# A decoder block on eight cores: the last items of the attention stream and the place of three value projections

## The chip, the cores and the metric

The kernel runs on the 8 NeuronCores of one Trainium2 chip, with the same program on every core and different data. The metric is the device time of the slowest core, in microseconds (us). The engines of a core are named as the profile names them: PE (matmul) with PEld (its weight loads), DVE (vector), ACT (activation), POOL, and SP, which here only issues DMAs.

## The reference

Each batch row passes an RMS norm and one input projection. From it come a gated linear recurrence (HGRN2), a block-sparse attention (MoBA), and two gates. Both branches are projected, gated, summed and projected out; a SwiGLU feed-forward network follows. 4 batches x 4096 tokens x 1024 columns, 8 heads of 128.

```
def reference(x, ...):
    h = rmsnorm(x, attn_norm_g[l])
    hq, hf, hi, hg, aq, ak, av, gl = jnp.split(h @ w_in[l], IN_SPLITS, axis=-1)
    y_hg = hgrn2_mix(hq, hf, hi, hg, lb_all[l], hg_out_norm_g[l]) @ w_branch_hg[l]
    att = moba_attention(rmsnorm(aq), rmsnorm(ak), av, rel_table)   # own block + top 3 past blocks of 256
    y_at = att @ w_branch_attn[l]
    gates = sigmoid(gl)
    x = x + (gates[0] * y_hg + gates[1] * y_at) @ w_out[l]
    h2 = rmsnorm(x, ffn_norm_g[l])
    x = x + (silu(h2 @ w_ffn_gate) * (h2 @ w_ffn_up)) @ w_ffn_down
```

## The kernel before

Two cores share a batch; each sees all 4096 tokens and owns every second block of 256, that is 2048 output tokens in 8 blocks. The program has four parts behind each other: attention and recurrence together (main), the gating of the two branches (merge), the output projection with the second norm (out), and the feed-forward network. Each engine has a program of its own, and semaphores tie them.

**Main** interleaves two streams on every engine. The recurrence is cut into 64 groups (8 heads x 8 groups of 512 tokens). A group's pieces stand at fixed slots `T_...`, 20 slots to a step, and reach over two steps and one slot: group 63 starts in step 63 and its last pieces (`T_KD` 21 to `T_OH` 40) stand in step 64 and at the start of step 65. On PE these are `T_KD` (transposes, L615), `T_A` (L624, L626), `T_SN` (L635), `T_O` (L644, L646) and `T_NS` (L690); between them ACT computes the exponentials `EX` (L811), DVE copies and scales (L970, L974, L1035), updates the state in three links (L984), and POOL makes four scaled states (L1097), for which `T_O` waits.

The attention is a list of items, `ITEMS`. For a head it holds 20 jobs and 72 units. A job projects 512 tokens: K and Q jobs (L479, L485: 8 matmuls of 512 columns) are followed on PE by a column sum (`sums`, L494) that waits for a square on ACT (L749), then by a logarithm and an exponential on ACT (L708, L711) and a scaling on DVE (L851). V jobs (L504: 32 matmuls of 128 columns) need one copy on ACT (L743) and nothing else. A unit pairs a query block with a key block: scores (`qk`, L528 with L532 or L530), an exponential on ACT (L736), a product with the selection mask on DVE (L896 for two units at once, L900 for one), for the newest blocks a product with the bias (L913, L916), and five units later (`PVLAG`) the products with V (`pv`, L559). Query block s_ has 2 s_ + 2 units. `EVAC_AT` places the division of a finished block on DVE (L921, L925), after which SP issues a transposing DMA into `attT` (L1204).

The first `NPRE` jobs of a head come before its units, the other V jobs after the units that `V_AFTER` names. After the first jobs, `gates` (L511) multiplies all queries with the block means, which needs the scaled last Q job; DVE selects the three best blocks; PE transposes the selection (`masks`, L518) in units 3 and 10; DVE copies it (L887); SP writes it to memory (L1188) and reads it back spread over all partitions (`mask_load`, L1198). The first product with a mask is that of units 6 and 7, which DVE reaches in its item of unit 9. Its result is needed by `pv` of unit 6 or 7 in PE's items of units 11 and 12.

`ITEM_AT`, made by `item_table`, says up to which item each engine's attention stream goes after each slot. It spreads the cost of all items (`JOB_COST`, per head 88.2 us) and of the group pieces (`H_COST`, 50.4 us for eight groups) evenly over the slots, so that 1 us of items has 0.57 us of group pieces beside it wherever it stands. The first four steps hold the norm of the input (items n) with the first jobs of head 0.

**Merge** runs 32 iterations `it` of four products with 8 matmuls of 512 columns each: ohgT with w_bh (L1259), attT with w_ba (L1263), the two gates (L1267, L1272). ACT takes a tanh of each gate (L1281, L1283), DVE multiplies (L1289, L1292), POOL adds. Iteration it takes four of the eight PSUM banks, and from it 2 on PE waits for DVE's products of it - 2.

## Time and profile before

| | us |
|---|---|
| three runs | 1916.87, 1919.07, 1976.74 |
| median | 1919.07 |
| the profiled execution, its own time | 1921.37 |
| its span, slowest core (0) | 1919.8 |
| spans of the eight cores | 1910.9 to 1919.8 |

The profiled execution spent 1.6 us outside its span. On core 0 the jobs of head 0 start at 28.3 us, those of head 1 at 227.2 us, those of head 7 at 1019.5 us, and the last unit's scores at 1147.7 us; iteration 0 of the merge starts at 1163.0 us and the output projection at 1385.7 us. A row of a windows view gives the length of the stretch and the busy time of each engine in it; PE's matmuls overlap in the pipeline, so that a stretch with full PE busy is one in which PE never waits, not one at its peak. PEclk is the share of the clock of TensorE that was granted.

### The profile page before, as it was taken

To read this page: it belongs to the slowest core of one execution; us is meant where nothing else is said; L and a number is where in the kernel's file an instruction comes from. 1 tells how busy PE (TensorE), PEld (TensorE's weight loads), DVE (VectorE), ACT (ScalarE), POOL (GpSimd) and SP (SyncE) were. 2 spreads that over 40 slices of the span, in tenths; PEclk is the share of its full clock that TensorE was granted. 3 is DMA by queue.
4 is the path that set the end of the run, shared out by engine and by line. 5 is a ranking of instruction groups with operands and counts; after the bars stand their busy time and mean duration, and the time that the engine had idled before them with its cause. 6 is when DMAs were issued, how large, how long until landed. Compare 5 with 4: busy or idle time off the path is not lost.

```text
span 1919.8 us, 44365 instructions; the slowest of 8 cores (1910.9 to 1919.8 us)
## 1 busy us (share of the span) xinstructions
PE 1764.3 (92%) x14815; PEld 1121.8 (58%) x14976; DVE 1089.5 (57%) x2412; ACT 1014.1 (53%) x1996; POOL 441.3 (23%) x662
## 2 busy tenths in 40 slices
PE   4768999989989999999899898999998999999999
PEld 3437867768678677686686773444444444444444
DVE  3677877778778687786776881221254334443111
ACT  5767878778788787787787781111143111111000
POOL 3432223223223223122222232233221111110000
PEclk9889999999999999999999998999999999999999
DMA  9553315225135034143131244233194874330332
GB/s 243 156 108 64 64 18 83 40 34 91 16 56 82 17 63 62 23 67 50 39 74 28 53 76 77 35 45 44 30 267 120 105 92 45 35 33 12 113 112 104
DMA packets 174011, 138.02 MB, mean 72 GB/s; under 512 B 105856, under 2 KB 146912, under 8 KB 173792
## 3 DMA queue, kind: packets, MB, share of 16 engines
q1 hardware_dynamic: 94320, 92.70, 20.8%
q0 software_dynamic: 79472, 42.48, 17.5%
q8 instruction: 128, 2.10, 0.5%
q14 instruction: 91, 0.75, 0.1%
HBM read 152.19 MB, written 17.02 MB: 88 GB/s over the span
## 4 chain that ended last, share of the span: by engine, by line
PE 71%; DVE 9%; issue 8%; ACT 7%; POOL 3%; DMA 2%; DVEq 0%; ACTq 0%; SPq 0%; POOLq 0%; another core or an unknown queue 0%
PE ps L1443 8%; PE ps L1462 8%; PE ps L1438 8%; PE ps L479 5%; PE ps L504 4%; PE ps L606 4%; PE ps L559 4%; PE ps L660 4%; PE ps L1259 3%; PE ps L1263 3%; PE ps L1272 3%; PE ps L1267 3%; PE ps L485 2%; PE ps L684 2%; PE ps L675 2%
## 5 line engine op out<-in xcount | busy, mean ns | idle before, releaser
L736 ACT ACTIVATE arena<-ps 128x512 bf16<-128x512 f32 (+1 forms) x560 | 306.4, 593 | 47.1 <-PE ps L532 41.8
L559 PE MATMUL ps<-arena 128*128 128x129 bf16 x2240 | 220.1, 222 | 17.5 <-DVE arena L896 15.0
L559 PEld LDWEIGHTS ps<-arena 128*128 128x128 bf16 x2240 | 169.5, 99 | 41.4 <-issue 26.8
L1472 ACT ACTIVATE arena<-ps 128x512 f32<-128x512 f32 x88 | 52.4, 597 | 247.7 <-PE ps L1438 247.7
L896 DVE TENSOR_TENSOR arena<-arena 128x1024 bf16<-128x1024 bf16 x216 | 164.1, 761 | 32.2 <-ACT arena L736 28.7
L528 PE MATMUL ps<-arena 128*128 128x256 bf16 x576 | 157.2, 274 | 13.8 <-ACT arena L736 7.2
L1438 PE MATMUL ps<-hT,arena 128*128 128x512 bf16 x692 | 165.9, 380 | 4.0 <-DVE ohgT L1483 3.3
L1097 POOL TENSOR_SCALAR arena<-arena 128x128 bf16<-128x128 f32 x256 | 109.9, 447 | 247.9 <-DVE arena L984 217.2
L1443 PE MATMUL ps<-hT,arena 128*128 128x512 bf16 x688 | 165.8, 381 | 0.8
L1102 POOL TENSOR_TENSOR arena<-arena 128x512 f32<-128x512 f32 x64 | 96.1, 1502 | 249.8 <-DVE arena L1003 246.9
L1479 DVE SCALAR_TENSOR_TENSOR arena<-arena,ps 128x512 f32<-128x512 f32 x88 | 60.5, 688 | 153.5 <-ACT arena L1472 153.5
L606 PE MATMUL ps<-hT,arena 128*128 128x512 bf16 x466 | 137.1, 393 | 4.9 <-ACT hT L718 1.4
L532 PE MATMUL ps<-arena 128*128 128x256 bf16 x512 | 140.5, 274 | 0.0
L660 PE MATMUL ps<-arena,hT 128*128 128x128 bf16 x2048 | 139.0, 219 | 0.7 <-issue 0.3
L504 PE MATMUL ps<-arena,hT 128*128 128x128 bf16 x2048 | 125.8, 220 | 0.3
L660 PEld LDWEIGHTS ps<-arena,hT 128*128 128x128 bf16 x2048 | 122.9, 98 | 4.9 <-issue 0.3
L479 PE MATMUL ps<-hT,arena 128*128 128x512 bf16 x491 | 120.3, 387 | 3.1 <-ACT hT L718 1.4
L504 PEld LDWEIGHTS ps<-arena,hT 128*128 128x128 bf16 x2048 | 118.9, 98 | 2.8 <-issue 0.4
L1438 PEld LDWEIGHTS ps<-hT,arena 128*128 128x128 bf16 x704 | 68.8, 98 | 86.1 <-issue 4.0
L1443 PEld LDWEIGHTS ps<-hT,arena 128*128 128x128 bf16 x704 | 69.2, 98 | 84.1 <-issue 1.9
L1289 DVE SCALAR_TENSOR_TENSOR arena<-arena,ps 128x512 f32<-128x512 f32 x32 | 22.0, 688 | 153.0 <-ACT arena L1281 153.0
L851 DVE SCALAR_TENSOR_TENSOR arena<-ps,arena 128x512 bf16<-128x512 f32 x96 | 71.7, 747 | 61.5 <-ACT arena L711 61.3
(186 smaller groups left out, 3426.8 us busy)
## 6 DMA issues: line engine op xcount, KB each, us to landing
arena<-mask_d SPq DMA_DIRECT2D x216, 128.0 KB, 4.1
arena<-w_in POOLq DMA_DIRECT2D x72, 256.0 KB, 6.8
attT<-x_seq SPq DMA_DIRECT2D x16, 512.0 KB, 7.2
ohgT<-x_seq SPq DMA_DIRECT2D x16, 512.0 KB, 8.5
hT<-x_seq SPq DMA_DIRECT2D x16, 512.0 KB, 10.6
out<-hT SPq DMA_DIRECT2D x16, 512.0 KB, 8.7
hT<-out SPq DMA_DIRECT2D x32, 256.0 KB, 2.7
out<-hT SPq DMA_DIRECT2D x32, 256.0 KB, 2.0
```

The costliest lines, as they stand in the source:

```text
L479: mm = pe.matmul(PS[bank][:], Wk[:, kt, :], hT[:, kt, i * 512:(i + 1) * 512], start=(kt == 0), stop=(kt == 7))
L504: mm = pe.matmul(PS[bank][:, i * 128:(i + 1) * 128], hT[:, kt, t0:t0 + 128], Wv[:, kt, :], start=(kt == 0), stop=(kt == 7))
L528: pe.matmul(PS[bank][:, 0:256], ka, QT[:, q0:q0 + 256], start=True, stop=True)
L532: mm = pe.matmul(PS[bank][:, 256:512], kb, QT[:, q0:q0 + 256], start=True, stop=True)
L559: mm = pe.matmul(O[:, qi * 130:qi * 130 + 129], P[:, c:c + 128], Vaug[:, 2 * n + r_, 0:129], start=(n == 0 and r_ == 0 and qi == 0), stop= ...
L606: mm = pe.matmul(PS[5][:], Wf[:, kt, :], hT[:, kt, G * 512:(G + 1) * 512], start=(kt == 0), stop=(kt == 7))
L660: mm = pe.matmul(PS[5][:, i * 128:(i + 1) * 128], hT[:, kt, t0:t0 + 128], Wi[:, kt, :], start=(kt == 0), stop=(kt == 7))
L736: act.activation(out=PT[u % 6][:, 0:w], in_=PS[RB[("u", u)]][:, 0:w], func=AF.Exp).then_inc(S["a_exp"], 1)
L896: dve.tensor_tensor(out=P, in0=P, in1=mk.unsqueeze(2).broadcast_to([128, 2, 2, 256]), op=ALU.mult).then_inc(S["a_mul"], 1)
L1438: mm = pe.matmul(PS[b0][:], Wg5[p][:, kt, :], h2T[:, kt, cols], start=(kt == 0), stop=(kt == 7))
L1443: mm = pe.matmul(PS[b0 + 1][:], Wu5[p][:, kt, :], h2T[:, kt, cols], start=(kt == 0), stop=(kt == 7))
L1462: mm = pe.matmul(PS[it % 4][:], aT(ft)[:, tt * 128:(tt + 1) * 128], Wd5[ch][:, ft, :], start=(ft == 0), stop=(ft == NFT - 1))
```

## The change

Two edits to the list of items, and what they need elsewhere.

The V job of tokens 512 to 1023 stands after the first Q job instead of after the last, and those of blocks 3 and 4 stand before the units instead of after units 8 and 22. A head's jobs are now K0 V0 K1 Q0 V1 K2 K3 Q1 K4 K5 Q2 K6 K7 Q3 V2 V3 V4, and three V jobs are left between units, after units 36, 48 and 62.

Four items m0 to m3 follow the last unit of head 7. They hold iteration 0 of the merge, in the order gate 1, gate 0, bh, ba, and behind the first three of them `pv` of units 67 to 71, which stood after the loop. The pieces of DVE's last block (mask, bias, division) stand in the same items. The items are spread over 12 slots more, so that the last of them stand in slots 0 to 12 of step 64, beside the last pieces of group 63. `pe_merge` starts at iteration 1, in the order ba, bh, gate 0, gate 1, and waits in its first iterations only for the blocks that it reads. ACT now waits for all of attT and ohgT where PE did.

```
-            ("k", 6), ("k", 7), ("q", 3), ("v", 1), ("v", 2), ("v", 3), ("v", 4), ("v", 5), ("v", 6), ("v", 7)]
-    NPRE = 15
-    V_AFTER = {8: 15, 22: 16, 36: 17, 48: 18, 62: 19}
+            ("q", 2), ("k", 6), ("k", 7), ("q", 3), ("v", 2), ("v", 3), ("v", 4), ("v", 5), ("v", 6), ("v", 7)]
+    NPRE = 17
+    V_AFTER = {36: 17, 48: 18, 62: 19}
...
+    ITEMS += [(7, "m", i_) for i_ in range(4)]
...
+        slots += T_RS - NSLOT
...
+    M0 = {"bh": RB[("m", 2)], "ba": RB[("m", 3)], "g0": RB[("m", 1)], "g1": 3}
...
+            elif kind == "m":
+                merge_first(x)
+                for ui in ((67, 68), (69, 70), (71,), ())[x]:
+                    pv(7, ui)
...
-        for ui in range(72 - PVLAG, 72):
-            pv(7, ui)
...
+            elif kind == "m":
+                if x == 0:
+                    mask_mul(7, 70)
+                    bias_mul(7, 70)
+                elif x == 1:
+                    bias_mul(7, 71)
+                elif x == 3:
+                    evac(63)
...
     def pe_merge(pe):
-        for b in range(2):
-            pe.wait_ge(S[f"a_att{b}"], 512)
-        pe.wait_ge(S["h_oh"], 64)
-        for it in range(32):
+        for it in range(1, 32):
...
+            if it < 4:
+                for b in range(2):
+                    pe.wait_ge(S[f"a_att{b}"], 16 * (29 + g))
...
     def act_merge(act):
+        for b in range(2):
+            act.wait_ge(S[f"a_att{b}"], 512)
+        act.wait_ge(S["h_oh"], 64)
```

At the end of main, PE's program before has the pieces of group 63 behind each other (L635, then L644 to L646, then L690), then the last 19 matmuls of `pv` (L559), then the merge from iteration 0:

```order
L635 MATMUL ps<-arena 128x128 x4
L644 MATMUL ps<-arena 128x64 x2
L646 MATMUL ps<-arena 128x128
L644 MATMUL ps<-arena 128x64 x2
L646 MATMUL ps<-arena 128x128
L690 MATMUL ps<-arena,ones_bf 128x256
L559 MATMUL ps<-arena 128x129 x19
L1259 MATMUL ps<-ohgT,arena 128x512 x8
L1263 MATMUL ps<-attT,arena 128x512 x8
L1267 MATMUL ps<-hT,arena 128x512 x8
L1272 MATMUL ps<-hT,arena 128x512 x8
```

At the same place of PE's program now (L684 and L686 are `T_O`, L730 is `T_NS`, L571 is `pv`, L581, L587, L592 and L598 are gate 1, gate 0, bh and ba of iteration 0; L1305 is the first product of iteration 1):

```order
L686 MATMUL ps<-arena 128x128
L684 MATMUL ps<-arena 128x64 x2
L686 MATMUL ps<-arena 128x128
L581 MATMUL ps<-hT,arena 128x512 x8
L571 MATMUL ps<-arena 128x129 x8
L730 MATMUL ps<-arena,ones_bf 128x256
L587 MATMUL ps<-hT,arena 128x512 x8
L571 MATMUL ps<-arena 128x129 x8
L592 MATMUL ps<-ohgT,arena 128x512 x8
L571 MATMUL ps<-arena 128x129 x3
L598 MATMUL ps<-attT,arena 128x512 x8
L1305 MATMUL ps<-attT,arena 128x512 x8
```

The gates now stand between the last pieces of group 63, the transposed attention is read last, and five units (not in this piece) stand further up between the pieces for `T_KD`, `T_A` and `T_O`.

PE in head 4, from unit 8 to the start of unit 9, before (L528, L532 scores, L559 `pv`, L504 the V job, L675 and L644 pieces of a group):

```order
L528 MATMUL ps<-arena 128x256
L532 MATMUL ps<-arena 128x256
L559 MATMUL ps<-arena 128x129 x4
L504 MATMUL ps<-arena,hT 128x128 x32
L528 MATMUL ps<-arena 128x256
L532 MATMUL ps<-arena 128x256
L559 MATMUL ps<-arena 128x129 x4
L675 MATMUL ps<-hT,arena 128x256 x4
L644 MATMUL ps<-arena 128x64 x2
```

PE from unit 8 to unit 10 of head 4 now (L540, L544, L571 as L528, L532, L559 before; L700 a piece of a group, L530 the second transpose of the selection):

```order
L540 MATMUL ps<-arena 128x256
L544 MATMUL ps<-arena 128x256
L571 MATMUL ps<-arena 128x129 x4
L700 MATMUL ps<-arena,hT 128x128 x16
L540 MATMUL ps<-arena 128x256
L544 MATMUL ps<-arena 128x256
L571 MATMUL ps<-arena 128x129 x4
L540 MATMUL ps<-arena 128x256
L544 MATMUL ps<-arena 128x256
L571 MATMUL ps<-arena 128x129 x3
L530 MATMUL ps<-ident,arena 16x128 x8
```

No V job stands between units 8 and 9 any more.

PE in head 4 from the first V job behind the last Q job to `gates` (L511) before, with L494 the column sum of that Q job and the others pieces of a group:

```order
L504 MATMUL ps<-arena,hT 128x128 x32
L494 MATMUL ps<-arena,ones_bf 128x512
L644 MATMUL ps<-arena 128x64 x2
L646 MATMUL ps<-arena 128x128
L644 MATMUL ps<-arena 128x64 x2
L646 MATMUL ps<-arena 128x128
L675 MATMUL ps<-hT,arena 128x256 x4
L684 MATMUL ps<-hT,arena 128x256 x8
L690 MATMUL ps<-arena,ones_bf 128x256
L504 MATMUL ps<-arena,hT 128x128 x32
L511 MATMUL ps<-arena 128x16 x16
```

The same place now, from the Q job itself, with L497 the Q job, L516 the V jobs, L506 the column sums (of K7, then of the Q job), L700 a piece of a group and L523 `gates`:

```order
L497 MATMUL ps<-hT,arena 128x512 x8
L506 MATMUL ps<-arena,ones_bf 128x512
L700 MATMUL ps<-arena,hT 128x128 x32
L516 MATMUL ps<-arena,hT 128x128 x32
L506 MATMUL ps<-arena,ones_bf 128x512
L516 MATMUL ps<-arena,hT 128x128 x64
L523 MATMUL ps<-arena 128x16 x16
```

Between the column sum of the last Q job (L494 above, the second L506 here) and `gates` stood one V job with a few pieces of a group; now two V jobs stand there.

## Rows read from the trace of the kernel before

**Rows 1.** The page's span and its busy time of each engine:
```profile
span 1919.8 us, 44365 instructions; the slowest of 8 cores (1910.9 to 1919.8 us)
...
PE 1764.3 (92%) x14815; PEld 1121.8 (58%) x14976; DVE 1089.5 (57%) x2412; ACT 1014.1 (53%) x1996; POOL 441.3 (23%) x662
```

**Rows 2.** Windows: from the last unit's scores to iteration 1, and iteration 1:
```profile
1147.90:1171.52 23.62, 13.01 (x76) 7.04 (x76) 5.83 (x14) 4.96 (x9) 3.31 (x7) 0.71 0.67 110
1171.52:1178.43 6.91, 6.91 (x33) 3.14 (x32) 1.97 (x3) 1.33 (x3) 1.26 (x1) 1.00 1.06 186
```

**Rows 3.** The chain that ended last: start, us, what:
```profile
1134.53 0.22 PE ps L615 x4
...
1138.81 1.79 PE ps L504 x32
...
1142.58 0.11 PE ps L690
...
1145.37 0.11 PE ps L528
1145.48 0.11 PE ps L532
1145.59 0.23 PE ps L559 x4
...
1150.84 0.19 PE ps L624
...
1153.71 0.27 PE ps L644 x2
...
1158.08 0.93 PE ps L559 x7
...
1159.97 2.33 DMA attT<-arena
...
1163.03 3.19 PE ps L1259 x7
...
1168.07 1.73 PE ps L1267 x8
```

**Rows 4.** Timeline of POOL, ACT and DVE there; brackets: idle before, releaser:
```profile
1137.35 1.91 POOL L1097 TENSOR_SCALAR arena<-arena 128x128 bf16<-128x128 f32 x4
...
1152.16 1.41 POOL L1097 TENSOR_SCALAR arena<-arena 128x128 bf16<-128x128 f32 x4 [4.04 <-DVE arena L984]
...
1169.88 1.28 ACT L1281 ACT_TABLE_LOAD   x1 [13.54 <-PE ps L1267]
...
1172.49 0.68 DVE L1292 SCALAR_TENSOR_TENSOR arena<-arena,ps 128x512 f32<-128x512 f32 x1
```

**Rows 5.** PE's and DVE's waits from 150 to 1148 us: total, times, longest:
```profile
PE ps L559 <- DVE arena L896: 14.2, 21, 1.1
...
PE ps L511 <- DVE arena L851: 6.8, 6, 1.6
...
PE ps L624 <- DVE arena L970: 3.3, 8, 0.9
PE ps L615 <- ACT arena L811: 3.1, 10, 0.5
...
DVE arena L896 <- DMA arena<-mask_d: 2.3, 2, 1.3
```

**Rows 6.** Timeline of DVE and SP at head 4's first mask:
```profile
676.69 0.40 DVE L887 COPY arena<-ps 16x512 bf16<-16x512 bf16 x1
...
678.81 2.25 SPq L1198 DMA_DIRECT2D arena<-mask_d  x5
...
683.03 0.69 DVE L896 TENSOR_TENSOR arena<-arena 128x1024 bf16<-128x1024 bf16 x1 [1.04 <-DMA arena<-mask_d]
```

**Rows 7.** Windows of head 4: its jobs, units 0 to 36, units 23 to 36:
```profile
624.18:672.83 48.65, 46.66 (x434) 30.49 (x437) 33.94 (x81) 36.12 (x75) 11.15 (x19) 1.00 0.09 16
672.83:712.45 39.62, 36.07 (x451) 29.76 (x452) 33.91 (x94) 32.78 (x67) 7.84 (x13) 1.00 0.36 63
...
697.31:712.45 15.14, 14.46 (x191) 12.50 (x190) 13.46 (x32) 12.96 (x27) 3.66 (x6) 1.00 0.42 64
```

**Rows 8.** PE's waits from 60 to 145 us, in the norm's steps:
```profile
PE ps L494 <- ACT arena L749: 13.7, 4, 5.2
```

**Rows 9.** Timeline of PE and ACT there, behind job K6 of head 0:
```profile
127.16 0.59 PE L494 MATMUL ps<-arena,ones_bf 128*128 128x512 bf16 x1 [4.53 <-ACT arena L749]
...
127.90 0.60 ACT L708 ACTIVATE arena<-ps 128x512 f32<-128x512 f32 x1 [0.99 <-PE ps L494]
128.59 0.63 ACT L711 ACTIVATE arena<-arena 128x512 f32<-128x512 f32 x1
```

**Rows 10.** The page's DMA issues: count, size of each, us to landing:
```profile
arena<-w_in POOLq DMA_DIRECT2D x72, 256.0 KB, 6.8
```

More of the change, by code:

```diff
@@ L401, in build_program @@
                 users.append(("mt", 2 * h_ + MASK_TR[x_]))
+        elif kind == "m":
+            if x_ >= 1:
+                users.append(("m", x_))
         else:
@@ L411, in build_program, with merge_bank @@
         seen[RB[u_]] = u_
+    M0 = {"bh": RB[("m", 2)], "ba": RB[("m", 3)], "g0": RB[("m", 1)], "g1": 3}
+    def merge_bank(it, part):
+        if it == 0:
+            return M0[part]
+        return 4 * (it % 2) + ("bh", "ba", "g0", "g1").index(part)
     class Stream:
@@ L562, in pv, with merge_first @@
                 mm.then_inc(S["a_pv"], 1)
+        def merge_first(i):
+            if i == 0:
+                pe.wait_ge(S["a_tm"], 63)
+                pe.wait_ge(S["g1_in0"], 16)
+                for kt in range(8):
+                    pe.matmul(ps2(M0["g1"]), W4["g1"][0][:, kt, :], own512(kt, 0), start=(kt == 0), stop=(kt == 7))
+                return
+            bank = ring("m", i)
+            if i == 1:
+                pe.wait_ge(S["g0_in0"], 16)
+                for kt in range(8):
+                    pe.matmul(ps2(bank), W4["g0"][0][:, kt, :], own512(kt, 0), start=(kt == 0), stop=(kt == 7))
+            elif i == 2:
+                pe.wait_ge(S["bh_in0"], 16)
+                pe.wait_ge(S["h_oh"], 58)
+                for kt in range(8):
+                    pe.matmul(PS[bank][:], W4["bh"][0][:, kt, :], ohgT[:, kt, 0:512], start=(kt == 0), stop=(kt == 7))
+            else:
+                pe.wait_ge(S["ba_in0"], 16)
+                for b in range(2):
+                    pe.wait_ge(S[f"a_att{b}"], 16 * 29)
+                for kt in range(8):
+                    mm = pe.matmul(PS[bank][:], W4["ba"][0][:, kt, :], attT[:, kt, 0:512], start=(kt == 0),
+                                   stop=(kt == 7))
+                mm.then_inc(S["m_mm"], 2)
         pe.wait_ge(S["const"], 5)
@@ L737, in act_attn @@
                                    func=AF.Exp).then_inc(S["a_exp"], 1)
-            else:
+            elif kind != "m":
                 bank = RB[(kind, 20 * h + x)]
@@ L955, in dve_attn @@
             yield
-        mask_mul(7, 70)
-        bias_mul(7, 70)
-        bias_mul(7, 71)
-        evac(63)
     def dve_step(dve, j, s_):
@@ L1228, in sp_main @@
                 continue
-            if kind == "n":
+            if kind in ("n", "m"):
                 continue
@@ L1246, in pe_merge @@
     def pe_merge(pe):
-        for b in range(2):
-            pe.wait_ge(S[f"a_att{b}"], 512)
-        pe.wait_ge(S["h_oh"], 64)
-        for it in range(32):
+        for it in range(1, 32):
             ct, g = it // 4, it % 4
-            p, b0 = ct % 2, 4 * (it % 2)
+            p = ct % 2
             cols = slice(g * 512, (g + 1) * 512)
-            if it >= 2:
+            if it == 1:
+                pe.wait_ge(S["h_vt"], 64)
+            elif it >= 2:
                 pe.wait_ge(S["m_mb"], it - 1)
             if g == 0:
+                pe.wait_ge(S[f"ba_in{p}"], 16 * (ct // 2 + 1))
+            if it < 4:
+                for b in range(2):
+                    pe.wait_ge(S[f"a_att{b}"], 16 * (29 + g))
+            for kt in range(8):
+                pe.matmul(PS[merge_bank(it, "ba")][:], W4["ba"][p][:, kt, :], attT[:, kt, cols], start=(kt == 0),
+                          stop=(kt == 7))
+            if g == 0:
                 pe.wait_ge(S[f"bh_in{p}"], 16 * (ct // 2 + 1))
+            if it == 1:
+                pe.wait_ge(S["a_tm"], 64)
+            if it < 4:
+                pe.wait_ge(S["h_oh"], 58 + 2 * g)
             for kt in range(8):
-                pe.matmul(PS[b0][:], W4["bh"][p][:, kt, :], ohgT[:, kt, cols], start=(kt == 0), stop=(kt == 7))
-            if g == 0:
-                pe.wait_ge(S[f"ba_in{p}"], 16 * (ct // 2 + 1))
-            for kt in range(8):
-                pe.matmul(PS[b0 + 1][:], W4["ba"][p][:, kt, :], attT[:, kt, cols], start=(kt == 0), stop=(kt == 7))
+                pe.matmul(PS[merge_bank(it, "bh")][:], W4["bh"][p][:, kt, :], ohgT[:, kt, cols], start=(kt == 0),
+                          stop=(kt == 7))
             if g == 0:
                 pe.wait_ge(S[f"g0_in{p}"], 16 * (ct // 2 + 1))
+            if it == 1:
+                pe.wait_ge(S["h_S"], 192)
             for kt in range(8):
-                mm = pe.matmul(ps2(b0 + 2), W4["g0"][p][:, kt, :], own512(kt, g), start=(kt == 0), stop=(kt == 7))
+                mm = pe.matmul(ps2(merge_bank(it, "g0")), W4["g0"][p][:, kt, :], own512(kt, g), start=(kt == 0),
+                               stop=(kt == 7))
             mm.then_inc(S["m_mm"], 1)
@@ L1270, in pe_merge @@
                 pe.wait_ge(S[f"g1_in{p}"], 16 * (ct // 2 + 1))
+            if it == 1:
+                pe.wait_ge(S["h_m1"], 64)
             for kt in range(8):
-                mm = pe.matmul(ps2(b0 + 3), W4["g1"][p][:, kt, :], own512(kt, g), start=(kt == 0), stop=(kt == 7))
+                mm = pe.matmul(ps2(merge_bank(it, "g1")), W4["g1"][p][:, kt, :], own512(kt, g), start=(kt == 0),
+                               stop=(kt == 7))
             mm.then_inc(S["m_mm"], 1)
     def act_merge(act):
+        for b in range(2):
+            act.wait_ge(S[f"a_att{b}"], 512)
+        act.wait_ge(S["h_oh"], 64)
         for it in range(32):
-            q, b0 = it % 2, 4 * (it % 2)
+            q = it % 2
             act.wait_ge(S["m_mm"], 2 * it + 1)
```

15 lines of the change are left out of this document (8 added, 7 removed).

## The prediction

> **What bounds the kernel now.** I read the page first. PE is busy for 92% of the span, DVE for 57%, ACT for 53% [rows 1]: the kernel goes at PE's pace, and what can be won are places where PE waits. Next come the windows along the span, which show whether such places are spread or gathered. In main PE waits a little everywhere; in the merge, from iteration 1 on, it never does (6.91 us busy of 6.91, at the full clock) [rows 2]. Between the two lies one large hole, from the scores of the last unit to iteration 1: 23.62 us in which PE is busy for 13.01 and its clock is granted at 0.71 on average, so that part of it ran at 1.2 GHz [rows 2]; iteration 0's first product took 3.19 us for seven of its matmuls where 1.73 is usual for eight [rows 3]. The chain of waits says what the hole is: the last group's pieces one behind the other on PE, DVE, POOL and ACT, then the last `pv`, the division, and a transposing DMA of 2.33 us, which iteration 0 waits for [rows 3]. That chain is what edit one is laid over. Last I read the table of waits inside main and three windows of one head, because edit two takes V jobs from one place of all eight heads and puts them in another.
>
> **The seam (edit one).** First what PE has to do there. Iteration 0 costs 6.9 us at full clock (as iteration 1 does) [rows 2]. The last `pv`, 23 matmuls (19 in the piece of the order, 4 beside unit 71) at 0.23 us for four, cost 1.3 us [rows 3]. The last group's five pieces cost about 0.9 us: 0.22 us for four transposes in the step before, about as much for each of three others, and 0.11 for L690 [rows 3]. That is 9.1 us, so 14.5 of the 23.62 us are lost. This is the ceiling of edit one.
>
> What stays lost now? The group's chain is not shorter; it only has other work beside it. From `T_A` to `T_O` it takes 2.9 us (1150.84 to 1153.71) [rows 3]. Units 69 to 71 stand in it, 0.45 us each by the rows of one unit (0.11, 0.11, 0.23) [rows 3], with 0.2 us of state matmuls: some 1.5 us of cover, and 1.3 us of wait. Before `T_KD` and `T_A` PE will wait as it does in main, 0.3 us for the exponentials and 0.4 us for DVE's copy (3.1 us in 10 and 3.3 us in 8 waits) [rows 5]. `T_NS` costs nothing: gate 1 of iteration 0, 1.73 us [rows 3], hides ACT's square before it. The products with the masks of the last units can each hold PE as they do in main (14.2 us in 21 waits, 0.7 each) [rows 5]; I count two, 1.4 us. Sum 3.4 us, so the seam gives back 14.5 - 3.4 = 11.1, say 11 us. The bounds: 13 if DVE and POOL keep PE supplied, 8 if the chain from `T_KD` to `T_O` is hardly covered.
>
> The transposing DMA must be off the path for this. Behind the last `pv` (end 1159.0) it took until 1162.3 for attT to land [rows 3], then a table load of 1.28 us on ACT and the tanhs and products up to the end of DVE's second product, 1169.88 to 1173.17 [rows 4]: 3.3 + 3.3 = 6.6 us until iteration 2 may start. Behind the last `pv` PE has the ba product (1.73) and iteration 1 (6.9): 8.6 us. So 2.0 us are to spare, and the wait that moved from PE to ACT costs nothing. Behind ACT's wait only its tanhs are queued, and for these DVE and then PE wait, which is in the sum.
>
> One rule speaks a little against it. POOL's four scaled states took 1.91 us in the step before, beside DVE's mask products, and 1.41 us in the hole, where DVE was idle [rows 4]. The Trainium skill (SBUF — State Buffer, Who interferes with whom) says that a DVE instruction with two inputs in SBUF and a POOL instruction that reads SBUF exclude each other, since they share a read port. The trace agrees with that direction: with mask products beside them, the states would take 0.5 us more and the seam would give 10.5 us instead of 11.
>
> **Behind the last Q job.** `gates` waits 6.8 us in 6 heads for the scaling of the last Q job [rows 5]. A second V job, 1.79 us [rows 3], now stands in that latency, more than the longest single wait of 1.6 us [rows 5]. Gain 6.8 us; bounds 0 (the time is lost at the next wait, since DVE's selection follows from `gates`) and 6.8.
>
> **Units without V jobs.** Two V jobs leave units 0 to 36 of each head. With each, 1.79 us of PE time goes and, by the planner's ratio of 0.57, 1.0 us of group pieces. PE's own work is only moved. But a V job gives DVE nothing to do, and here two things lean on that.
>
> First the mask. In head 4 the selection was copied until 677.1, the spreading DMA was issued at 678.81 and its data ended a wait of DVE of 1.04 us at 683.03 [rows 6]. There are two such waits in the whole trace, 2.3 us together [rows 5]; in the other heads the DMA was just in time. The V job behind unit 8 was its cover. Now DVE arrives 2.8 us earlier and waits up to that much. PE needs the product in unit 11 or 12; in the three units that follow unit 9 it has 1.4 us of units and some group pieces, so part of the wait reaches it.
>
> Second DVE's load. Units 0 to 36 of head 4 took 39.62 us, DVE busy 33.91, or 86% [rows 7]. Without the V jobs and their share of the groups the stretch has 39.62 - 2 x 2.8 = 34.0 us; DVE's work falls by no more than the 2.0 us of group time, to 31.9: 94%. In units 23 to 36, at 89% (13.46 of 15.14) [rows 7], PE already waited for DVE. So some waits grow. Lower bound 0: these jobs only ever gave DVE time. Upper bound: all of what the V jobs covered returns, 2 x 1.79 = 3.6 us a head. I take 1 us a head, near the lower end, because DVE's work still fits into the stretch; over 8 heads 8 us lost. The jobs' own stretch (PE busy 46.66 of 48.65) [rows 7] takes two V jobs more without harm: ACT is at 74% and DVE at 70% there.
>
> **The norm's steps.** PE waits 13.7 us in 4 times for a square on ACT behind K and Q jobs [rows 8]. The first four steps now hold V1 in place of K6, and behind K6 PE waited 4.53 us [rows 9]. ACT is the late one, and a V job spares it a logarithm and an exponential, 1.2 us [rows 9]. K6 comes later instead, where it costs ACT the same. I take 2 us of gain; bounds 4.5 of gain and 2 of loss, since every later job of head 0 stands at another place among the norm's items.
>
> POOL now waits for the last Q job one item earlier in its program, and ACT's two bias exponentials stand one item earlier; both engines have time in that stretch, so I put them at nothing; without that cover, one POOL piece late would cost PE some 0.4 us a head.
>
> **The sum.** 11 + 6.8 - 8 + 2 = 11.8, say 12 us less than the profiled execution's own 1921.4, that is 1909.4. That execution lay 2.3 us over the median of the runs shown, 1919.1, so a median of **1907 us** is forecast.
>
> **The rivals.**
> (a) Units keep pace. DVE catches up in pieces that I count as lost, and K6's wait goes whole: 11 + 6.8 + 4.5 = 22 us, 1897. For it: DVE's work still fits. Against it: 94%.
> (b) The V jobs were the units' cover, and the kernel gets slower. All 3.6 us come back as waits of PE for DVE's mask products, 8 x 3.6 = 28.6 us, against 11 + 6.8 + 2 = 19.8 of gains: 9 us slower, 1928. It decides from 19.8 / 8 = 2.5 us a head. For it: the late mask and 14.2 us of such waits [rows 5]. Against it: `pv` runs five units behind the scores, so DVE has some 2 us of delay free.
> (c) The seam's wait is moved, not hidden. If DVE divides the last block over 2.0 us late (it has masks, biases and the last group's pieces in the same slots), iteration 2 waits instead of iteration 0, and with a chain hardly covered the seam gives about 6: 1912.
> (d) The edit does not do what it says: gate 0's weights are fetched by POOL in unit 64, now behind two other fetches, and hold iteration 0 as the DMA of attT did. Such a fetch takes 6.8 us to land [rows 10]; from unit 64 to gate 0 PE has eight units (3.6), gate 1 with its `pv` (2.2) and the waits above (2.0), 7.8 us, so only a queue behind the other two would do it. The seam then gives about 2: 1916.
>
> **How the numbers follow.** The forecast 0.55, (a) 0.18, (b) 0.10, (c) 0.12, (d) 0.05. Its own bounds by the terms reach from 13 + 6.8 - 0 + 4.5 = 24 us of gain (1895) to a loss at all the worst ends at once. A range of 1894 to 1918 holds the forecast, (c), (d) and nearly all of (a), and leaves out (b) and the worst sums. A change of 2%, 38 us, is about what a measurement of this kernel can tell from none. No case reaches it: the whole hole, all of `gates` and K6's wait make 14.5 + 6.8 + 4.5 = 26. So faster by over 2% 0.02, within 2% 0.96, slower by over 2% 0.02.
>
> **What the profile of the changed kernel would show.** Iteration 0's products between the last group's pieces, no stretch of half clock at the seam, and 10 to 13 us from the last unit's scores to iteration 1 instead of 23.6. No wait of `gates` for the scaling. Waits of DVE for the mask's DMA in most heads, 1 to 3 us each, and more waits of PE for mask products before unit 36. Fewer waits behind K and Q jobs before 145 us. I am wrong if units 0 to 36 take more than 2.5 us a head beyond what the two V jobs took away, or if iteration 2 waits for a product of iteration 0.

## The result, and the profile after

The changed kernel takes 1910.46 us in the median of 7 runs, the kernel before 1920.11 us beside it. The ratio is 0.9936, with a 95% interval of 0.9921 to 0.9951: between 9.4 and 15.2 us less, 12 in the middle. The forecast was 12 us less, 1907 us, in a range of 1894 to 1918. Medians here hold runs in which one die ran at a lowered clock and ratios leave these out, so that the two need not agree to the last microsecond. The profiled execution took 1905.71 us; its page (span, then busy time by engine) answers to [rows 1]:

```profile
span 1904.2 us, 44383 instructions; the slowest of 8 cores (1896.2 to 1904.2 us)
...
PE 1756.0 (92%) x14813; PEld 1113.9 (58%) x14976; DVE 1091.1 (57%) x2412; ACT 1014.3 (53%) x1996; POOL 441.2 (23%) x662
```

The work of no engine has changed much; the time went out of PE's waits and its half clock. Where, a table of stretches says. Each number is the mean over the eight cores of one profiled execution, in us, cut at the starts of PE's first K0, of units 0, 37 and 63 and of the first product behind the merge. "Seam" reaches from unit 63 of head 7 through the merge. "Half clock" is the part of a stretch by which PE's matmuls ran longer than at full clock, because the 1.2 GHz level was granted. Where a "lost time" of PE is named below, it is the time between the starts of two matmuls beyond the first one's own time at the granted clock, summed over heads 1 to 7 and averaged over the cores in the same way.

| | head 0 | jobs, heads 1-7 | units 0-36 | units 37-62 | units 63-71, heads 1-6 | heads 1-7, sum | seam | rest | all |
|---|---|---|---|---|---|---|---|---|---|
| before | 225.3 | 341.6 | 313.4 | 203.2 | 54.6 | 912.8 | 243.9 | 532.5 | 1914.6 |
| after | 222.7 | 376.2 | 281.7 | 204.3 | 51.3 | 913.5 | 232.2 | 531.9 | 1900.3 |
| half clock, before | 16.8 | | | | | 4.7 | 2.9 | 3.5 | 27.9 |
| half clock, after | 12.8 | | | | | 2.2 | 0.6 | 2.4 | 18.0 |

The seam gave 11.7 us, head 0 gave 2.6, and the seven heads as a whole gave nothing. Two things stand behind these numbers. 37 matmuls of the recurrence, 2.3 us at full clock, that stood behind unit 63 of head 7 now stand ahead of it, since the items fall behind the group pieces; like for like the seam gave 9.4 us and the seven heads 1.6. And 9.9 of the 14.3 us in the last column are half clock. Windows of the seam (stretch, length, then PE and the other engines busy; the third number from the end is the granted clock) answer to [rows 2]:

```profile
1144.16:1156.89 12.73, 10.70 (x68) 5.81 (x67) 3.04 (x9) 2.27 (x6) 2.68 (x5) 0.87 0.54 81
1146.72:1150.07 3.35, 3.35 (x17) 1.50 (x17) 0.00 (x0) 0.38 (x1) 0.00 (x0) 0.61 0.89 156
1156.89:1163.80 6.91, 6.90 (x32) 3.13 (x32) 1.98 (x3) 2.96 (x4) 2.69 (x3) 1.00 0.60 103
```

From the last unit's scores to iteration 1 it is now 12.73 us, where it was 23.62 [rows 2]. The chain of the same stretch (start, us, what) answers to [rows 3]:

```profile
1144.16 0.33 POOL arena L1141
...
1144.51 2.08 POOL arena L1141 x3
...
1146.72 0.22 PE ps L684 x2
...
1147.12 2.95 PE ps L581 x8
1150.06 0.87 PE ps L571 x8
...
1151.08 1.73 PE ps L587 x8
...
1153.31 1.67 PE ps L592 x7
...
1155.16 1.73 PE ps L598 x8
1156.89 1.73 PE ps L1305 x8
```

L581, L587, L592 and L598 are iteration 0 (gate 1, gate 0, bh, ba), with the last `pv` (L571) between them. PE has one hole left: it waits until 1146.72 for POOL's four scaled states. These took 2.42 us, where they took 1.41 in the idle hole before and 1.91 beside DVE [rows 4]. Behind that wait gate 1 needs 2.95 us for its eight matmuls, and the clock granted in that stretch is 0.61: part of it ran at the 1.2 GHz level. On five of the eight cores of this execution gate 1 kept the full clock.

The waits from 150 to 1144 us (total, times, longest) answer to [rows 5], L571 to its L559, L664 and L655 to its L624 and L615. L715 is the group's first product that waits for the state update, and L540 the scores, which wait for the copy of a selection because they take its PSUM bank. Below them stand the two waits at the seam:

```profile
PE ps L571 <- DVE arena L936: 13.5, 24, 1.3
PE ps L715 <- DVE arena L1028: 10.6, 16, 1.9
PE ps L540 <- DVE arena L927: 7.1, 9, 1.8
PE ps L655 <- ACT arena L851: 5.4, 14, 0.7
PE ps L664 <- DVE arena L1014: 5.2, 9, 1.0
...
DVE arena L936 <- DMA arena<-mask_d: 9.9, 9, 2.8
...
ACT L1342 <- DMA attT<-arena: 6.5, 1, 6.5
...
PE ps L684 <- POOL arena L1141: 2.0, 1, 2.0
```

Before, the waits of L715 and L540 were these:

```profile
PE ps L675 <- DVE arena L984: 6.4, 8, 3.4
...
PE ps L528 <- DVE arena L887: 2.8, 4, 1.6
```

No row is left of `gates` waiting for the scaling of the last Q job. DVE's wait for the mask's transfer has grown from 2.3 us in 2 places [rows 5] to 9.9 in 9. The transposing DMA of attT now holds ACT for 6.5 us, and PE not at all. In head 4 the first mask (timeline) and the windows of the jobs, of units 0 to 36 and of units 23 to 36 answer to [rows 6, 7]; the last two end here behind the V job of unit 36 and there ahead of it:

```profile
677.54 0.40 DVE L927 COPY arena<-ps 16x512 bf16<-16x512 bf16 x1
...
680.69 3.35 SPq L1242 DMA_DIRECT2D arena<-mask_d  x5
...
684.22 0.69 DVE L936 TENSOR_TENSOR arena<-arena 128x1024 bf16<-128x1024 bf16 x1 [0.85 <-DMA arena<-mask_d]
```

```profile
617.35:672.68 55.33, 52.71 (x523) 35.84 (x529) 35.95 (x85) 39.60 (x81) 12.88 (x20) 1.00 0.08 15
672.68:714.72 42.04, 35.73 (x424) 29.51 (x423) 36.11 (x102) 32.75 (x67) 10.97 (x17) 0.96 0.28 64
698.32:714.72 16.40, 15.11 (x199) 12.90 (x197) 14.97 (x34) 13.26 (x28) 5.42 (x7) 1.00 0.28 58
```

The mask is 6.7 us on its way from the copy to the product, and DVE is there before it. It is so in all seven heads of this core, by 0.8 to 2.8 us, and in six or seven heads of every other. Head 4 alone misleads: from its first job to unit 37 it grew from 90.5 to 97.4 us, while heads 2, 3 and 5 shrank. The experiments show that the place of the items among the group pieces does this. PE's waits in the norm's steps, 60 to 140 us, answer to [rows 8]:

```profile
PE ps L506 <- ACT arena L789: 6.7, 2, 5.8
PE ps L646 <- ACT arena L789: 5.1, 1, 5.1
```

That is 11.8 us against 13.7.

### The profile page after: what moved, and what is told of

Same layout as the page of the kernel before. It is cut to its first block, busy times and chain, and to the rows that moved or that the text cites. A ratio compares the mean times of both kernels' runs of the same rounds, so it can differ in the third digit from the quotient of the medians.

```text
span 1904.2 us, 44383 instructions; the slowest of 8 cores (1896.2 to 1904.2 us)
## 1 busy us (share of the span) xinstructions
PE 1756.0 (92%) x14813; PEld 1113.9 (58%) x14976; DVE 1091.1 (57%) x2412; ACT 1014.3 (53%) x1996; POOL 441.2 (23%) x662
## 4 chain that ended last, share of the span: by engine, by line
PE 69%; DVE 9%; issue 8%; DMA 5%; ACT 5%; POOL 3%; SPq 0%; DVEq 0%; ACTq 0%; POOLq 0%
PE ps L1504 8%; PE ps L1523 8%; PE ps L1499 8%; PE ps L516 5%; PE ps L491 5%; PE ps L700 4%; PE ps L571 3%; PE ps L646 3%; PE ps L1329 3%; PE ps L1314 3%; PE ps L1321 3%; PE ps L1305 3%; PE ps L497 2%; PE ps L724 2%; DMA hT<-x_seq 2%
## 5 line engine op out<-in xcount | busy, mean ns | idle before, releaser
L571 PE MATMUL ps<-arena 128*128 128x129 bf16 x2240 | 217.6, 220 | 16.1 <-DVE arena L936 13.5
L571 PEld LDWEIGHTS ps<-arena 128*128 128x128 bf16 x2240 | 166.7, 98 | 42.9 <-issue 28.7
L936 DVE TENSOR_TENSOR arena<-arena 128x1024 bf16<-128x1024 bf16 x216 | 168.0, 778 | 26.5 <-ACT arena L776 15.8
L540 PE MATMUL ps<-arena 128*128 128x256 bf16 x576 | 156.2, 272 | 15.8 <-DVE arena L927 7.1
L646 PE MATMUL ps<-hT,arena 128*128 128x512 bf16 x468 | 136.1, 391 | 10.4 <-ACT arena L789 5.1
L700 PE MATMUL ps<-arena,hT 128*128 128x128 bf16 x2048 | 139.3, 219 | 2.4 <-DMA arena<-w_in 1.0
L544 PE MATMUL ps<-arena 128*128 128x256 bf16 x512 | 139.4, 272 | 0.0
L700 PEld LDWEIGHTS ps<-arena,hT 128*128 128x128 bf16 x2048 | 123.3, 98 | 7.7 <-issue 2.7
L516 PE MATMUL ps<-arena,hT 128*128 128x128 bf16 x2048 | 124.3, 219 | 0.3
L516 PEld LDWEIGHTS ps<-arena,hT 128*128 128x128 bf16 x2048 | 117.5, 98 | 2.6 <-issue 0.4
## 6 DMA issues: line engine op xcount, KB each, us to landing
hT<-x_seq SPq DMA_DIRECT2D x16, 512.0 KB, 10.2
```

Source lines behind the costliest of these rows:

```text
L516: mm = pe.matmul(PS[bank][:, i * 128:(i + 1) * 128], hT[:, kt, t0:t0 + 128], Wv[:, kt, :], start=(kt == 0), stop=(kt == 7))
L540: pe.matmul(PS[bank][:, 0:256], ka, QT[:, q0:q0 + 256], start=True, stop=True)
L544: mm = pe.matmul(PS[bank][:, 256:512], kb, QT[:, q0:q0 + 256], start=True, stop=True)
L571: mm = pe.matmul(O[:, qi * 130:qi * 130 + 129], P[:, c:c + 128], Vaug[:, 2 * n + r_, 0:129], start=(n == 0 and r_ == 0 and qi == 0), stop= ...
L646: mm = pe.matmul(PS[5][:], Wf[:, kt, :], hT[:, kt, G * 512:(G + 1) * 512], start=(kt == 0), stop=(kt == 7))
L700: mm = pe.matmul(PS[5][:, i * 128:(i + 1) * 128], hT[:, kt, t0:t0 + 128], Wi[:, kt, :], start=(kt == 0), stop=(kt == 7))
```

## The experiments

Each ran beside the kernel before on one chip; the sums by stretch are made as in the table above. Line numbers shift by a few lines between the kernels.

**The two parts, each alone.** The first kernel is the changed one with the old order of jobs, the second the kernel before with the new one:

```
e1   JOBS, NPRE = 15, V_AFTER = {8: 15, 22: 16, 36: 17, 48: 18, 62: 19}   # as before
e2   JOBS, NPRE = 17, V_AFTER = {36: 17, 48: 18, 62: 19}                  # as after
```

> The changed kernel with the order of jobs and the V jobs between units of the kernel before; only iteration 0 of the merge among the last items is kept. Theory (the gain is the seam's): 11 to 12 us faster than the kernel before, from unit 63 of head 7 to the output projection about 232 us where the kernel before takes 244, everything ahead of it as before. Rival (the order of jobs brings the gain, and the seam's wait only moves): no more than 4 us faster.

> The kernel before with the new order of jobs and three V jobs between units; the end of main and the merge are untouched. Theory (gates' wait and the norm's gain are paid back by the units without V jobs): within 4 us of the kernel before, with gates' wait of 6.8 us gone, 2 to 3 us won before head 1, and about 10 us more lost in units 9 to 36 of heads 1 to 7. Rival (the order of jobs is where the gain comes from): 8 us faster or more. Rival (the V jobs were the units' cover): 9 us slower or more.

Measured: the seam alone 1910.83 us, ratio 0.9963 (0.9951 to 0.9976), 7 us faster; the jobs alone 1929.44 us, ratio 1.0063 (1.0050 to 1.0077), 12 us slower. The jobs alone cost more than the 9 us that the rival with the V jobs as cover asked for. In the profiles the seam shrinks by 11.0 us in e1 and not at all in e2 (232.9 and 244.3), as it should. In e1 five of the eight cores wait for gate 0's weights, 0.4 to 3.7 us; on the worst of them iteration 1 begins 16.4 us behind the last scores, and that core ends last. And heads 1 to 7 do what I had not foreseen:

| heads 1 to 7, us | jobs as before | jobs as after |
|---|---|---|
| without edit one | 912.8 | 923.5 (e2) |
| with edit one | 918.1 (e1) | 913.5 |

Each edit makes the heads slower when it is alone, by 5.3 and 10.7 us, and both together cost 0.7. With edit one 2.3 us of each sum are the recurrence's moved matmuls; like for like it is 3.0 and 10.7 us slower, and 1.6 faster together. My theory that the new order costs about nothing misses in e2. So edit one reaches into the heads. It has two lines there that are no part of the merge: the planner counts 12 slots more and 4 x 1.8 us more, and so every item falls behind the group's steps a little further with each head.

**The pace without the merge.**

```
 e2 +     total += 4 * 1.8
    +     slots += T_RS - NSLOT
```

> The kernel before with the new order of jobs (as the experiment with the jobs alone), and beside it only the two numbers of the change that set the pace: the planner counts 12 slots and 4 x 1.8 us more, so that the items fall behind the group's steps by a little more with each head. No piece of the merge is moved. Theory P (the 10.7 us that the jobs alone lost in heads 1 to 7 come from where the group's pieces of a step fall among the items, and the change moves that with its pace): heads 1 to 7 need 913 us up to unit 63 of the last, within 3 us of the changed kernel's 913.5, and each head within 1.5 us of that kernel's (134.7, 129.3, 129.5, 134.5, 128.6, 132.4, 124.5); the seam stays long (244 us), so the ratio to the kernel before is about 1.001, 10 us under the jobs alone. Rival M (the new order of jobs costs these 10.7 us wherever the pieces fall, and the merge's first piece gives them back in some other way): heads 1 to 7 need 921 to 926 us, ratio 1.006.

Measured: 1915.14 us, ratio 0.9981 (0.9971 to 0.9990). Heads 1 to 7 take 915.0 us, head by head 134.6, 129.3, 129.2, 134.3, 130.8, 132.2 and 124.6: six of them within 0.4 us of the changed kernel's, the fifth 2.2 over. The seam stays long, at 240.1 (e2 244.3). Theory P holds in the heads: two numbers of the planner, without a change of any work or of the order of items, are worth 8.5 us there, and 10.8 like for like. Of these 4.7 us are half clock (6.8 in e2, 2.1 in e5) and the rest waits. The ratio came out lower than the theory's 1.001. PE's waits on the slowest core say where, first e2, then e5 (total, times, longest; the same five waits, L559 being L561 there and so on):

```profile
PE ps L559 <- DVE arena L896: 18.9, 29, 1.5
PE ps L528 <- DVE arena L887: 9.8, 8, 3.0
PE ps L675 <- DVE arena L984: 7.4, 12, 1.3
PE ps L690 <- ACT arena L785: 6.1, 6, 1.3
PE ps L624 <- DVE arena L970: 5.9, 10, 1.3
```

```profile
PE ps L561 <- DVE arena L898: 14.1, 24, 1.5
PE ps L677 <- DVE arena L986: 10.6, 15, 1.9
PE ps L530 <- DVE arena L889: 7.4, 8, 1.8
...
PE ps L692 <- ACT arena L787: 3.6, 6, 1.1
PE ps L626 <- DVE arena L972: 4.0, 8, 0.9
```

Four of the five waits shrink and one grows, 48.1 to 39.7 us in sum. L675, L690 and L624 are pieces of the group, L528 and L559 scores and `pv`: it is a matter of which item stands beside which piece. In e2 the wait of `gates` was gone as well, but PE's lost time in the jobs stayed at 23.0 us (23.8 before), because these pieces waited instead; in e5 it is 18.6.

**Items ahead, items behind.** To see whether any shift does such things, the same order of items was moved by 4 to 5 slots either way, with V5 behind unit 8 (next experiment):

```
    +     lead = 2.8 * max(0.0, min(1.0, 8 * y, 8 * (1 - y)))     # e10: -2.8
          while ... spent + 0.5 * item_cost(ITEMS[done]) <= total * y + lead:
```

> The changed kernel with V5 behind unit 8 and V6 behind unit 48 (the experiment with V5 at unit 8, whose heads 1 to 7 needed 907.2 us), and beside it the planner's target raised by 2.8 us from head 1 to head 6: every item there stands 4 to 5 slots earlier among the pieces of the group's steps, while the start and the merge's pieces stay where they were. The order of the items is the same. Theory P (where the pieces of a step fall among the items decides several us): single heads move by 1 to 4 us against 133.1, 129.6, 128.5, 133.7, 127.5, 131.1, 123.7, and the sum of heads 1 to 7 differs from 907.2 by 4 us or more here or in the run with items behind; the sign is not forecast. Rival (the place among the pieces is worth nothing by itself; what differed between the jobs alone and the same with the new pace was the end of main): both sums within 2 us of 907.2.

> The same with the target lowered by 2.8 us from head 1 to head 6, so that each item there stands 4 to 5 slots later among the pieces. Theory P and its rival expect what is said of the run with the items ahead: single heads 1 to 4 us away from 133.1, 129.6, 128.5, 133.7, 127.5, 131.1, 123.7, and one of the two sums 4 us or more away from 907.2; or, by the rival, both within 2 us.

> The changed kernel with V5 behind unit 8 and V6 behind unit 48 once more, beside the two others on one chip. If V5 behind unit 8 is the cover that the first mask needs, it stays under the changed kernel's ratio of 0.9936 to 0.9945: 0.991 to 0.993, with heads 1 to 7 at 907 us within 2. If its 0.9929 was chance of the set of runs, it comes out at 0.994 with heads 1 to 7 at 911 us or more.

Measured, with the ratio and the seven heads:

```
e9  ahead   0.9909 (0.9896 to 0.9922)   129.1 129.1 131.4 128.5 132.4 130.8 125.5   sum 906.9
e11 plan    0.9922 (0.9910 to 0.9934)   133.4 129.5 128.5 133.8 127.5 131.2 123.9   sum 907.8
e10 behind  0.9931 (0.9918 to 0.9944)   130.9 132.3 128.5 127.7 136.6 129.2 124.4   sum 909.6
```

Half of theory P holds: single heads move by up to 9 us. For the other half the sums lie within 2.7 us, not 4. But in e10 2.3 us of the recurrence's matmuls moved from heads 1 to 7 into head 0; like for like its sum is 911.9, 5.0 us over e9, and 3.9 of these are half clock (0.3 in e9, 3.2 in e11, 4.2 in e10). So a shift by a few slots is worth some 5 us in the heads, and the difference of e2 and e5 is about twice that. That it comes from the pace is shown; why just e2's set of places is so bad stays open.

**V5 behind unit 8, as a cover for the first mask.** Before the change V3 stood there.

```
    -     V_AFTER = {36: 17, 48: 18, 62: 19}
    +     V_AFTER = {8: 17, 48: 18, 62: 19}
```

> The changed kernel with the V job that stands after unit 36 placed after unit 8 instead (V jobs between units after 8, 48 and 62). Theory (in units 9 to 36 the late mask DMA is what costs): DVE's waits for the mask DMA, about 1 us a head, are gone, units 0 to 36 together take 5 to 8 us less over heads 1 to 7, and the kernel is 3 to 8 us faster than the changed one. Rival (DVE's load costs, wherever the V job stands): units 9 to 36 win nothing beyond the V job's own time, the longer run without a V job to unit 48 loses as much, and the kernel is within 2 us of the changed one or slower.

Measured: 1902.90 us, ratio 0.9929 (0.9913 to 0.9945), and in e11 0.9922. Heads 1 to 7 take 907.2 us instead of 913.5, units 0 to 36 of them 272.8 instead of 281.7; PE's lost time in units 9 to 22 falls from 23.0 to 15.1 us (14.9 before the change), and in the heads DVE waits for a first mask in two of seven. The intervals of the ratios overlap with the changed kernel's; the profiles' 6 us in the heads, twice, are the better evidence. Head 0 gives 2 to 3 us of it back (225.5 and 225.0 instead of 222.7), and units 37 to 62 another 2. One of the two V jobs had indeed been the cover of the mask; with it back, units 9 to 22 lose no more than before the other was taken away.

**The first masks from long ago**, to tell the late mask from DVE's load. The first seven masks of a head are those of the head before, so that their transfers wait for no selection; the kernel attends by another head's selection there.

```
    +     hm = c // NM - 1 if c % NM < 7 and c >= NM else c // NM    # rows of the head before
    -     r0 = 66 * (c // NM) + MROW[s_] + 2 * m
    +     r0 = 66 * hm + MROW[s_] + 2 * m                            # loads issued at unit 0
```

> The changed kernel, but in heads 1 to 7 the first seven masks are those of the head before, whose rows have long been in memory: their loads are issued at unit 0 and depend on no selection (this changes the computation: seven masks of each head are wrong; the stores, the selection and the number and size of the transfers stay). Theory (PE lost 23.0 us in units 9 to 22 where it lost 14.9 before, because the spread of the first mask comes late in every head): DVE's waits for the first mask, 0.8 to 2.8 us in each of seven heads, 8.9 us together, are gone, PE loses 15 to 17 us in these units, and the run is 6 to 8 us under the changed kernel's on this chip, a ratio of 0.990. Rival (DVE's load, 94% by the estimate, makes PE wait): the waits for the mask's transfer go, but PE still loses 20 us or more there, because DVE's products queue anyway, and the time stays within 3 us of the changed kernel's.

> The changed kernel itself, on the same chip as the three others, so that they can be compared with it within one set of runs: 0.9936 of the kernel before, 0.992 to 0.995, and heads 1 to 7 at 913.5 us within 2 us.

Measured on one chip: the changed kernel 1909.85 us, 0.9945 (0.9930 to 0.9959), and with old masks 1903.88 us, 0.9921 (0.9905 to 0.9936); the intervals overlap. DVE's waits for the transfer and PE's for the copy of a selection, the changed kernel's repeat first:

```profile
DVE arena L936 <- DMA arena<-mask_d: 11.4, 8, 3.0
PE ps L540 <- DVE arena L927: 7.5, 9, 1.8
```

```profile
DVE arena L936 <- DMA arena<-mask_d: 0.7, 1, 0.7
PE ps L540 <- DVE arena L927: 4.9, 6, 1.8
```

PE's lost time in units 9 to 22 falls from 21.9 to 17.3 us and the heads from 913.2 to 908.9. The theory asked for 15 to 17 us and 6 to 8 us of gain, the rival for 20 us or more; 4.6 us says that the late mask is the larger part of what these units lost (7.0 over before). The rest is not shown to be DVE's load: with old masks the wait that is left over the kernel before is that of the group's product for the state update, 2.3 us where it was 0.1, and the old order of jobs at the new pace (e1) has it too, 2.4 us (seven heads, mean over the cores).

**Gate 1 ahead of the last group's output.** Item m0, gate 1 with two `pv`, goes into the wait for POOL:

```
    +     table[NSLOT * 64 + 7] = ITEMS.index((7, "m", 0)) + 1
```

> The changed kernel with the item of gate 1 of iteration 0 one slot earlier, ahead of the last group's T_O instead of behind it. Theory (what is still lost at the seam is PE's 2.0 us of wait for POOL's scaled states and the half clock of the product after it): T_O waits no more, gate 1 takes 1.7 us instead of 2.95, and the seam gives 2.5 to 3.2 us more. Rival (the end of the last group's chain and the last division set the end, whatever stands ahead of T_O): iteration 2 then waits for DVE's products of iteration 0, and less than 1 us is won.

Measured: 1908.34 us, ratio 0.9961 (0.9937 to 0.9984), seam 232.3 us: no gain. The wait for POOL is covered, and on every core gate 1 runs at full clock. But PE then comes sooner to gate 0, whose weights are not there. This is the wait of core 7, which ends last:

```profile
PE ps L588 <- DMA arena<-w_in: 2.8, 1, 2.8
```

By core it is 0.0 to 3.1 us. On the three cores that wait 2.7 us or more the half clock stands behind this wait now, and they are the three that end last (1907.2 to 1907.7 us, the others by 1901.9). In the changed kernel itself two of eight cores wait for these weights, 1.2 and 1.4 us. Rival (d) of the prediction was there, but behind another wait.

**Small products beside POOL.** In the last head the mask products of units 65 to 70 are cut to two columns, so nearly all of that work is left out:

```
    +     w = 2 if h == 7 and x >= 65 else 256
          dve.tensor_tensor(out=P[:, :, :, 0:w], in0=P[:, :, :, 0:w], in1=mk[:, :, 0:w]..., op=ALU.mult)
```

> The changed kernel, but the products with the masks of units 65 to 70 of the last head touch 2 columns of each piece instead of 256 (this leaves out nearly all of these products). They stand beside POOL's four scaled states of the last group, which took 2.42 us in the changed kernel and 1.41 us in the kernel before where DVE was idle. Theory (DVE's products with two inputs in SBUF slow POOL's reading): the four take 1.4 to 1.6 us, and PE's wait for them ahead of the last group's output falls from 2.0 us to about 1. Rival (they are slow for another reason, a DMA or the table of the engine): they stay at 2.2 us or more. Also to be read: whether gate 1, which ran 2.95 us at a granted clock of 0.61 behind the wait of 2.0 us, runs at the full clock (1.73 us) behind a shorter wait.

Timeline of POOL and PE's waits on core 1:

```profile
1142.50 1.41 POOL L1145 TENSOR_SCALAR arena<-arena 128x128 bf16<-128x128 f32 x4 [2.42 <-DVE arena L1032]
```

```profile
PE ps L587 <- DMA arena<-w_in: 2.6, 1, 2.6
PE ps L684 <- POOL arena L1145: 1.0, 1, 1.0
```

The four scaled states take 1.41 us instead of 2.42, and so on all eight cores, and PE's wait is halved, from 2.0 to 1.0 us. The theory holds. Only these rows of this kernel are read, not its time. Gate 1 ran at full clock on core 1, but it did so on most cores of the changed kernel too, so that this run does not settle what the shorter wait is worth to the clock. And again what was saved is lost at gate 0's weights.

**Gate 0's weights earlier**, on top of e9. In the other heads the same line fetches the next head's V weights, which so come earlier too:

```
    -     V_AFTER = {8: 17, 48: 18, 62: 19}          # and POOL's fetch at x == 64
    +     V_AFTER = {8: 17, 48: 18, 56: 19}          # and POOL's fetch at x == 58
```

> The kernel with the items ahead (ratio 0.9909), with two more edits: V7 stands behind unit 56 instead of 62, and POOL fetches the first weights of gate 0 (which take the place of Wv, so V7 must be through) in unit 58 instead of 64, so that this fetch is issued ahead of the weights of the second column tile and not behind them. In the run with the items ahead PE came to gate 0 of iteration 0 and waited for these weights on all eight cores, 0.1 to 2.3 us by core, and on four of them gate 0 then took 2.7 to 3.5 us instead of 1.9; iteration 1 began 9.7 to 13.2 us behind the last unit's scores, 11.4 in the mean. Theory (the transfer of gate 0's weights is what bounds the seam once gate 1 fills the wait for POOL, as rival (d) of the prediction had it): no wait for them on any core, no slow gate 0, iteration 1 begins 9.2 to 9.9 us behind the last scores on every core, and the run is 1 to 3 us below the one with the items ahead, a ratio of 0.990. Rival (the fetch is slow because others share the transfers, not because it is issued late): it still lands late on some cores and iteration 1 begins at 11 us or more in the mean, with the ratio at 0.991.

Measured: ratio 0.9878 (0.9845 to 0.9911), of three runs between 1895.87 and 1897.21 us: the fastest version, against 1899.37 us for e9. The intervals of the ratios overlap. The chain shows the difference, first core 1 of e9, then core 7 of e12:

```profile
1136.25 10.17 DMA arena<-w_in
...
1146.56 3.16 PE ps L589 x8
```

```profile
1138.96 1.73 PE ps L583 x8
...
1142.00 0.27 PE ps L732
1142.27 1.85 PE ps L589 x8
...
1148.20 1.73 PE ps L1307 x8
```

In e9 the fetch, issued behind four others, took 10.17 us to land, and gate 0 (L589) behind the wait ran slowly. In e12, issued ahead of the four, it lands in 4.5 to 5.3 us (7.9 to 10.2 in e9), no core waits for it, and iteration 1 begins 9.6 us behind the last scores on all eight cores, from start to start (9.7 to 13.2 in e9, 10.9 to 12.5 in the changed kernel). That is 1.8 us less than e9 in the mean; heads 1 to 7 became shorter by 2.4 us besides, with V7 and the other fetches moved. Now the next limit shows, on one core of eight (and on one of e4, 1.0 us), in which iteration 2 waits for a product of iteration 0, the mechanism of rival (c). Core 4's wait:

```profile
PE ps L1307 <- DVE arena L1355: 1.2, 1, 1.2
```

## Why the prediction held, point by point

**The total** is right: 12 us less forecast, 9.4 to 15.2 measured. That it is right is in part luck. Of the 14.3 us between the two profiled executions 9.9 are half clock and 4.4 waits, while the sum is one of waits, with the clock only inside the seam's hole; the mean granted clock rose on every core, from 0.978 to 0.983 before to 0.986 to 0.990. And the pace, which the sum leaves out, decides what edit two is worth.

**The seam** was to give 11 us. From the last scores to iteration 1 it gave 11.8 in the mean over the cores (23.6 to 11.9), and from unit 63 on 11.7. But 2.3 us of that are paid in the heads, where the moved matmuls now stand; like for like the seam gave 9.4, inside the bounds of 8 and 13, of which 7.1 are waits and 2.3 half clock. Inside the sum sizes differ: the wait for POOL was put at 1.3 us and is 2.0, and two waits for mask products at 1.4 together, where the core of the profile has 0.4. No stretch of half clock was to be left; on three of eight cores there is one behind the wait, and gate 1 takes 1.2 to 1.6 us longer than its 1.73. POOL's four states were put at 0.5 us more beside DVE's products, and left out of the sum; it is 1.0 us, 2.42 against 1.41 with the products taken away (e7). The Trainium skill (SBUF — State Buffer, Who interferes with whom) says that a DVE instruction with two inputs in SBUF and a POOL instruction that reads SBUF exclude each other; the trace agrees. The transposing DMA is off PE's path, as worked out.

**`gates`**: the waits of 6.8 us went whole, on every core. What was won is less: PE's lost time in the jobs fell from 23.8 us to 18.6 in e5, whose jobs are as long as the changed kernel's (376.3 and 376.2), and in e2 hardly at all. The rest came back in waits of group pieces, which the lower bound allowed for.

**The norm's steps**: 2 us forecast. PE's waits for ACT's squares fell by 1.6 us in the mean over the cores (13.7 to 12.1), but all its waits in these steps together are as before (22.6 and 22.3). Head 0 became 2.6 us shorter, and its half clock is 4.0 us less; e1, with the old order of jobs, shortened it by 3.2. So the time of head 0 does not show this term.

**Units without V jobs**: 1 us a head was taken as lost, at the low end of 0 to 3.6. Units 0 to 36 shrank by 31.7 / 7 = 4.5 us a head; without loss it would have been the 5.6 of two V jobs with their group time. So 1.1 us a head went. The late first mask is the larger part (e3, e6), but it came to PE by another way than the one named. In units 9 to 22 of the seven heads PE's waits for mask products grew by 1.2 us only (4.1 to 5.3, mean over the cores), those of the scores for the copy of the second selection by 2.4 (1.9 to 4.3): in DVE's program this copy stands behind the product that waits for the mask. DVE's load, the second cause named, is not shown.

**The step that failed** is the reading of edit one as the seam alone. "That chain is what edit one is laid over" leaves out its two planner lines, which move every item of heads 1 to 7 against the group's steps. The new order of jobs is worth +10.7 us in the heads at the old pace (e2) and -4.6 at the new (913.5 against 918.1). My price for it, -6.8 and +7 in seven heads, came out right only because both edits are made together. Had edit two been asked for alone, the forecast would have been wrong by about 13 us, on the side of rival (b), though through waits for the selection's copy, waits of group pieces and half clock more than through mask products. I costed waits by their rows, as if each would stay where it was; but a shift by a few slots redistributes them among the heads by up to 9 us each. And outside the seam I put the clock at nothing, where 7.6 us of half clock went.

**The rivals.** (a) fell: the units lost their 1.1 us a head. (b) fell for both edits together. (c) did not occur in the changed kernel (on any of its cores) and appears when the seam is shortened further. (d) was given 0.05 as a whole, with two fetches ahead of gate 0's weights; there are four. As a limit in waiting it is real, 1.2 and 1.4 us on two cores and up to 3.7 in e1, and e4 lost at it what it had won.

## What to carry to other kernels

Where one table paces two interleaved streams, any edit that changes its totals moves every piece in it: price that shift, or test it alone, before crediting or blaming the work that was moved, and see how much of a gain is granted clock. When a hidden wait is covered, look at once for what lands next (here POOL, then a weight fetch queued behind four others, then the product two iterations back) and move that too. A job that gives another engine nothing to do may be the only cover of a transfer; keep one such job where the transfer is under way.

## What the runs showed of the hardware

PE waited 2.0 us ahead of gate 1, on every core. Behind it the granted clock fell to the 1.2 GHz level in part of gate 1 on three of eight cores in one execution of the changed kernel, on two in another, and on none in e1: the same wait costs 0 or some 1.2 to 1.7 us, by core and by execution. A fetch of 256 KB takes 6.8 us to land in the median [rows 10]; behind four others, issued in the 3.3 us ahead of it, it took 10.17 us on core 1 of e9 and 7.9 to 10.2 over the cores; the same fetch ahead of these four took 4.5 to 5.3 us (e12).
